# Reordering the row maxima of an attention stage, moving weight splits, and merging two transposes of a transformer kernel

**Profiler page.** How to read it: one execution, slowest core, us unless ns; L and a number is a source line. 1 busy time by engine, 2 the same in 40 slices (tenths; PEclk the granted TensorE clock), 3 DMA queues, 4 the chain that set the end, 5 groups by cost and what they waited for, 6 DMA issues and landing times. The chain is left out here.

```text
span 840.9 us, 10709 instructions
## 1 busy us (share of the span) xinstructions
PE 800.8 (95%) x4000; PEld 620.0 (74%) x4000; DVE 494.8 (59%) x837; ACT 394.5 (47%) x721; POOL 39.9 (5%) x55
## 2 busy tenths in 40 slices
PE   4999999999999999999999999899889999999997
PEld 2477787776666777877766778677668888888886
DVE  3373423226678675699655766588776654546453
ACT  4342221327777765567544655625154444344431
POOL 1020000000001000111000001000010000000000
PEclk9999999999999999999999999999989999999999
DMA  9963553345000062348211157733214465556521
GB/s 339 386 207 137 201 200 140 107 154 200 2 1 1 1 239 82 104 158 320 100 51 51 27 184 256 256 141 101 75 51 150 163 214 184 191 157 222 183 89 50
DMA packets 70437, 123.43 MB, mean 147 GB/s; under 512 B 2618, under 2 KB 28556, under 8 KB 70260
## 3 DMA queue, kind: packets, MB, share of 16 engines
q1 hardware_dynamic: 69344, 120.37, 41.4%
q0 software_dynamic: 512, 1.18, 0.6%
q10 hardware_dynamic: 532, 1.21, 0.4%
HBM read 121.69 MB, written 1.06 MB: 146 GB/s over the span
## 5 line engine op out<-in xcount | busy, mean ns | idle before, releaser
L753 PE MATMUL psum<-w_lo,act_hi 128*128 128x512 f32 (+1 forms) x752 | 293.7, 391 | 0.0
L752 PE MATMUL psum<-w_hi,act_hi 128*128 128x512 f32 (+1 forms) x712 | 290.2, 408 | 1.9 <-DVE act_lo L1850 0.8
L754 PE MATMUL psum<-w_hi,act_lo 128*128 128x512 f32 (+1 forms) x712 | 277.6, 390 | 0.0
L1785 DVE TENSOR_TENSOR w_lo<-raw,w_hi 128x2048 fp32r<-128x2048 f32 (+1 forms) x77 | 173.9, 2265 | 131.5 <-ACT w_hi L1253 131.0
L1253 ACT ACTIVATE w_hi<-raw 128x2048 fp32r<-128x2048 f32 (+1 forms) x77 | 145.5, 1894 | 106.8 <-PE psum L754 36.6
L752 PEld LDWEIGHTS psum<-w_hi,act_hi 128*128 128x128 f32 x712 | 134.5, 189 | 55.5 <-issue 27.7
L753 PEld LDWEIGHTS psum<-w_lo,act_hi 128*128 128x128 f32 x752 | 142.7, 190 | 26.2 <-issue 1.2
L754 PEld LDWEIGHTS psum<-w_hi,act_lo 128*128 128x128 f32 x712 | 134.3, 189 | 28.8
L1753 POOL TENSOR_TENSOR rstd<-ms,half_neg 128x1 f32<-128x1 f32 (+3 forms) x38 | 33.5, 882 | 582.8 <-DVE ms L1821 582.8
L1387 ACT ACTIVATE sc<-psum,nmax 128x512 f32<-128x512 f32 (+1 forms) x64 | 36.7, 581 | 25.5 <-DVE nmax L1989 25.4
L1316 ACT ACTIVATE sc<-psum 128x512 f32<-128x512 f32 (+1 forms) x62 | 33.3, 538 | 13.9 <-PE psum L852 12.7
(11 more groups left out here) (248 smaller groups left out, 901.7 us busy)
## 6 DMA issues: line engine op xcount, KB each, us to landing
raw<-in_a_w_in SPq DMA_DIRECT2D x16, 1024.0 KB, 9.3
raw<-in_ada_w SPq DMA_DIRECT2D x16, 1024.0 KB, 5.1
raw<-in_w_out SPq DMA_DIRECT2D x12, 1024.0 KB, 5.2
raw<-in_w_gate SPq DMA_DIRECT2D x22, 512.0 KB, 4.1
raw<-in_w_up SPq DMA_DIRECT2D x22, 512.0 KB, 5.2
raw<-in_w_down SPq DMA_DIRECT2D x11, 1024.0 KB, 5.0
raw<-in_b_w_in SPq DMA_DIRECT2D x10, 1024.0 KB, 7.5
raw<-in_w_in SPq DMA_DIRECT2D x10, 1024.0 KB, 5.3
```

Of the source, the lines that this page charges most:

```text
L752: pe.matmul(oh, x_hi, hi, start=(k == 0), stop=False)
L753: pe.matmul(o[:, 0:n], x_hi, lo, start=False, stop=False)
L754: mm = pe.matmul(oh, x_lo, hi, start=False, stop=(k == KT - 1))
L1785: ins = dve.tensor_tensor(rest, weights, hi.bitcast(F32), ALU.subtract)
```

**Starting point.**

| | us |
|---|---|
| median of 3 runs | 841.96 (841.88 to 843.19) |
| the profiled execution's own time | 843.19 |
| its span, first to last instruction | 840.9 |

**Computes.**

```
q, k, v, z = split((rms_norm(x) * (1 + scale) + shift) @ w_in)     # 512 tokens, 4096 columns
o1 = softmax(q[..., 0, :] @ k[..., 0, :].T * scale) @ v            # two score matrices a head
o2 = softmax(q[..., 1, :] @ k[..., 1, :].T * scale) @ v
o  = rms_norm(o1 - lam * o2, subln_g) * (1 - lambda_init)
y  = (o * silu(z)) @ w_out                                         # 2 chunks of 512 columns
x  = x + gate * rms_norm(y, post_g)
```

**Modification.** Four things are edited. The steps that hold splits become 0, 5, 15, 17, 30. The bank plan counts banks of to_feature by the number of the tile and not by its position in the list. In stage out0 TensorE transposes tiles 1 and 3 together behind the unit (0, 2), where tile 1 stood ahead of that unit; ScalarE handles the unit (0, 2) ahead of the features of tiles 1 and 3, where it stood behind them. And VectorE takes the maximum of step p + 1 ahead of the combination of step p in every step, where it did so in even steps alone.

```
-SPLITS_BESIDE0 = [0, 4, 14, 18, 30]
+SPLITS_BESIDE0 = [0, 5, 15, 17, 30]
...
     def to_feature(stage, tiles):
-        for n, t in enumerate(tiles):
+        for t in tiles:
             for h in range(2):
-                put((stage, t, h), 2 + (2 * n + h) % 4)
+                put((stage, t, h), 2 + (2 * t + h) % 4)
...
             to_feature("turn_o0", [2], zbuf)
             gemm_unit("out0", 0, 0)
-            to_feature("turn_o0", [1], zbuf)
             gemm_unit("out0", 0, 2)
-            to_feature("turn_o0", [3], zbuf)
+            to_feature("turn_o0", [1, 3], zbuf)
             gate_row(0, 0, 0)
...
             def unit_out0(c, t):
+                out_unit("out0", c, t)
                 if (c, t) == (0, 2):
                     to_feature("turn_o0", [1, 3])
-                out_unit("out0", c, t)
...
             for p in range(NT * HEADS):
-
-                if p % 2:
-                    comb0(p)
                 if p + 1 < NT * HEADS:
                     max0(p + 1)
-                if p % 2 == 0:
-                    comb0(p)
+                comb0(p)
                 if p:
                     beside0(p - 1)
```

**Outcome.** Run time went up by 1.7%.

| | before | after |
|---|---|---|
| median, us | 841.92 (841.76 to 843.19, 4 runs) | 855.3 (853.88 to 858.17, 4 runs) |
| the profiled execution's own time | 843.19 | 856.31 |
| its span | 840.9 | 854.0 |

The changed kernel is slower: the ratio is 1.0167, with a 95% interval of 1.0148 to 1.0185. The ratio makes 14.1 us and the two medians 13.4; all 21 executions on record of the changed kernel have a median of 856.25. The forecast was 853.6, the range 849.0 to 856.5. The profiled executions differ by 13.1 us, where the sum had 11.6.

A forecast was written before the change was run, and what follows sets the result against it. TensorE, busy 95% of the span, was taken to bound the kernel. 9.2 us more in the loop and 2.4 behind the attention made 11.6, taking the median of 841.96 to 853.6 us; range 849.0 to 856.5.

The forecast's parts named there:

- the sum: Whole kernel: 9.2 us more in the attention loop plus 2.4 behind the attention, 11.6 us in all.
- The odd combination: Attention loop: queued behind the reduction, it makes heavy to light 3.97 us, light to heavy 3.64; even waits go.
- The gating steps: Loop, gated in steps 21 and 29: holds VectorE for 2.19 us, making the interval 4.1 for 3.64; twice 0.48.
- The split of step 5: Loop: VectorE's half runs in the next even step, ahead of the heavy maximum; costs 0.2 us.
- That of step 17: Loop: like the split of step 5, with a small mean behind it; costs 0.3 us.
- The collision of step 16: Loop: step 15's split queues on VectorE behind step 16's tanh and gate; 2.57 us wait ahead of step 17's transposes.
- The bank stall: Behind the attention: tile 3's transposes wait for VectorE to empty tile 1's banks; 2.4 us, last transposes ending at T + 4.2.
- The clock: Rival, 12%: TensorE's clock falls after the gaps in step 16 or behind the attention, 1 to 2 us each; 855 to 857.

The follow-up runs named there:

- Order alone: Kernel before, with VectorE taking the maximum of p + 1 ahead of the combination of p in every step, nothing else: 849.9 us, ratio 1.0084.
- the four buffers in both orders: Four buffers of rinv (the reciprocals) in place of two: in the kernel before 841.78 us, ratio 0.9987; in the changed kernel 856.88 us, ratio 1.0159.
- the run with the split in step 14: Changed kernel with the split of step 15 moved back to step 14: 852.59 us, ratio 1.0125.
- the splits alone: Kernel before with the splits in steps 0, 5, 15, 17, 30 and nothing else: 849.15 us, ratio 1.0076.
- The run with the banks put back: Changed kernel with the bank plan of before, all else as changed: 852.35 us, ratio 1.0114.
- edits behind the attention alone: Kernel before with only the new bank plan and the new order of TensorE and ScalarE in out0: 846.32 us, ratio 1.0045.

**Why the prediction was right, and where it was not.**

**The odd combination** (part 1) held to 0.02 us: 3.98 for 3.97, 3.62 for 3.64, and the even waits gone. Order alone shows it without the other edits, and the four buffers in both orders show by which queue.

**The gating steps** came as forecast: steps 20 to 22 and 28 to 30 took 8.07 us each, 0.47 more than a pair, where the sum had 0.48. The working behind that 0.48 is not sound: its terms, 0.1 + 2.19 + 0.61 + 1.32, make 4.22 and not the 4.1 that it gives; the interval was 4.09. **The split of step 5** cost 7.83 - 7.60 = 0.23, forecast 0.2. **That of step 17** cost 7.63 - 7.60 = 0.03 where the sum had 0.3; in the run with the split in step 14 it was 0.33 (4.31 for 3.98). A likely reason is that the slow step 17 gave ScalarE and VectorE the time; in the run with the split in step 14 that step was not slow.

**The collision of step 16** was forecast at 2.57 for the interval; it was 6.21 - 3.98 = 2.23. The 0.3 between are ScalarE's: the tanh and gate came at 256.18, 1.23 behind the heavy transposes, where the sum had 1.55. The run with the split in step 14 shows that the collision is the cause, and the splits alone, which lost 2.56 there, that it lies in the place of the split and not in the order.

**The bank stall** (part 3): 4.25 for 4.2. The run with the banks put back shows that it is the banks alone.

**The clock** is the step that failed. It stood among the rivals at 12%, at 1 to 2 us for each of two gaps, and was no term of the sum. In the profiled execution both gaps had it: behind the wait of step 17 the light step took 5.20 for 3.64, 1.56 more, and behind the bank stall the gate rows took 1.02 more and the first matmul 337.64 - 336.43 = 1.21, where the kernel before has 324.10 - 323.47 = 0.63, 0.58 more:

```profile
324.10 0.39 PE L753 MATMUL psum<-w_lo,act_hi 128*128 128x512 f32 x1
```

That is 1.56 + 1.02 + 0.58 = 3.2 us. The sum of the profiled pair is then: the loop 10.1 (8.5 without the clock, forecast 9.2), behind it 2.4 and 1.6 for the clock, 14.1 in all. Two things give 1.0 back. The loop of after began 0.56 sooner (step 0 at 193.28, before at 193.84), and from the second pair of gate rows to the end it was 854.0 - 348.39 = 505.6 us where before had 840.9 - 334.80 = 506.1. So 13.1.

That the forecast came within 1.7 us of the median is in part luck. The sum lacked 3.2 us of clock, and about half of that was made up by what it had too large: 0.7 in the loop, mostly the collision and the split of step 17, and the 1.0 from outside the edited stretches.

The mechanism of that rival was right, and its size; its chance was too low. The loop's small gaps could not speak against it, since none of them was over 0.9 us. The Trainium skill, "TensorE: Matmul & The Clock Gate", HAM oscillation, says that waits between groups of matmuls can put the array back to half rate, each time anew. It tells this of waits longer than the ones here, so it bears on this case in kind alone, and the prediction leaned too hard on it where it called this case the likely one by that rule. The traces agree in kind: after the waits of 2.50 and 2.15 us the clock fell to 0.72 in the windows above. Of the four kernels here with the 2.15 us wait behind the attention, three had the fall in their profiled execution (changed, edits behind the attention alone, and changed with four rinv: gate rows 2.34, 2.63 and 2.36 us) and the one with the split in step 14 had not. The 2.50 us wait ahead of step 17 had it in all three executions that hold it (5.20 us each); with the splits alone the longest single wait was 1.37, and there was none. So behind the attention the wait alone does not decide it. Whether it is a matter of the single execution, or of what else differs in the kernel with the split in step 14, is not shown, for one execution of each was profiled. The spread fits the former: the changed kernel's executions lie from 853.9 to 858.8, and of the 21 the 10 with a mean clock up to 0.986 have a median of 857.2, the 11 others 855.3. It is not proof, for a slower clock anywhere makes an execution longer, and the third block has waits of its own with a clock of 0.93 behind them.

**What to carry to other kernels.**

In a queue that runs in order, an instruction whose input is late must not stand ahead of one whose input is ready: read how long the engine idles ahead of it, and what is queued behind that could have run. A wait in one kind of step (the even ones here) is better taken away at its cause, here that a small value had only two buffers, than by an order that spends the slack of the other kind. A formula that gives out banks is part of the schedule: two names that are used directly one behind the other need different banks. And a gap of 2 us on TensorE is to be priced with some slow clock behind it: here it cost 1.6 us each time that it came.

**What the runs showed that I had not expected.**

- The same wait of 2.15 us, in the same place, had behind it a clock of 0.66 in one kernel's profiled execution (gate rows 2.63 us) and 1.00 in another's (1.32 us).
- In the order of before, the move of three splits by one step each lost 6.4 us by its ratio, nearly as much as the order alone (7.1), since a late heavy maximum made the next interval long too.
- The stretch ahead of the loop, which no edit touches, ended between 193.1 and 196.0 us in the profiled executions. That is as much as some of the effects here, and a reason to read the loop from the timeline and not from the total.
